# A Mamba-2 scan run between the weight tiles of z's projection

### Which function is being tuned?

```python
def mamba2_mixer(h, w_in, conv_w, conv_b, dt_bias, a_log, d_skip, norm_w, w_out):
    zxbcdt = h @ w_in                                    # 1024 -> 2048 z + 3072 xbc + 32 dt
    z, xbc, dt = jnp.split(zxbcdt, [D_INNER, D_INNER + D_XBC], axis=-1)
    xbc = jax.nn.silu(causal_depthwise_conv(xbc, conv_w, conv_b))
    xs, bmat, cmat = jnp.split(xbc, [D_INNER, D_INNER + N_SSM_GROUPS * D_STATE], axis=-1)
    dt = jax.nn.softplus((dt + dt_bias).astype(f32))
    a = -jnp.exp(a_log.astype(f32))
    y = ssd_chunked_scan(xs, dt, a, bmat, cmat) + d_skip.astype(f32)[:, None] * xs
    y = rms_norm(y * jax.nn.silu(z), norm_w)
    return y @ w_out
```

### Which lines change?

The projection is cut into ten groups of 512 columns, in the order B, C, the four groups of inputs, the four groups of z. A tile now holds 512 columns of two 128-row blocks of the weights instead of 1024 columns of one, so there are still 40 tiles with twelve matmuls each; both token blocks of a group lie in the two halves of one PSUM pair. The first two groups take turns at the start. The scan goes group by group (both chunks of a group one after the other) rather than chunk by chunk, and its steps are placed at fixed tiles: unit u goes in behind tile 21 + 2u and out behind tile 25 + 2u; ScalarE's and VectorE's shares are placed three tiles later in their own queues. z's groups all use one PSUM pair; each half is freed by its own Silu. The gating by z is now a step of its own. Six output weight tiles, instead of eight, are scaled ahead, at fixed tiles too. The five warming matmuls ahead of the first unit are gone.

```diff
-    z_s = place("z_s", [P, T, DI], f32, U_AT)
+    z_s = place("z_s", [P, 2, T, HALF], f32, U_AT)
...
-    GATED_AHEAD = 8
+    GATED_AHEAD = 6
...
-    SUNITS = [(c, g) for c in range(T) for g in range(SG)]
...
-    PROJ_GROUPS = (2, 3, 4, 0, 1)
+    SUNITS = [(c, g) for g in range(SG) for c in range(T)]
+    NU = len(SUNITS)
...
+    PROJ_COLS = (2 * DI, 2 * DI + HALF) + tuple(DI + g * HALF for g in range(SG)) + tuple(g * HALF for g in range(SG))
+    PROJ_ORDER = ([(0, 0), (1, 0), (0, 1), (0, 2), (0, 3), (1, 1), (1, 2), (1, 3)]
+                  + [(g, kp) for g in range(2, 10) for kp in range(KD // 2)])
+    PROJ_END = [max(i for i, (gi, _) in enumerate(PROJ_ORDER) if gi == g) for g in range(10)]
+    Z0 = 6
...
+    def group_pair(g):
+
+        if g >= Z0:
+            return 0, base + 3 + g - Z0
+        return g % 2, base + g // 2
+
+    def unit_pair(what, u):
+
+        return (2, base + u) if what == "a" else (1, base + 3 + u)
...
-    def conv_in_at(q):
-        return KD + 2 + 2 * q
+    CONV = (8, 9, 10, 11, 0, 1, 2, 3, 4, 5, 6, 7)
...
+    def conv_in_at(s):
+        return 6 + 2 * s
+
+    def conv_back_at(s):
+        return conv_in_at(s) + 4
+
+    def unit_in_at(u):
+        return 21 + 2 * u
+
+    def unit_out_at(u):
+        return 25 + 2 * u
...
 # SyncE: the loads
-                g, k = PROJ_GROUPS[i // KD], i % KD
-                load(no, w[k * P:(k + 1) * P, g * TW:(g + 1) * TW])
+                g, kp = PROJ_ORDER[i]
+                load(no, w[2 * kp * P:2 * (kp + 1) * P, PROJ_COLS[g]:PROJ_COLS[g] + HALF].rearrange("(h p) n -> p h n", h=2))
...
 # ScalarE
+            def z_of_group(j):
+
+                act.wait_ge(z_full, j + 1)
+                if j >= 2:
+                    act.wait_ge(y_ready, 2 * j - 2)
+                act.activation(z_s[:, j % 2, 0, :], acc[0][:, 0:HALF], ACT.Silu).then_inc(z_ready, 1)
+                act.wait_ge(w_used, spl0["proj"] + PROJ_END[Z0 + j] + 1)
+                act.activation(z_s[:, j % 2, 1, :], acc[0][:, HALF:2 * HALF], ACT.Silu).then_inc(acc_done[0], 1)
...
+                if i not in DECAYS_FIRST:
+                    conv_silu(i)
+                for u in range(NU):
+                    if i == unit_out_at(u) + LEAD and u % 2 == 0:
+                        state_out(u)
+                for u in range(NU):
+                    if i == unit_in_at(u) + LEAD:
+                        unit_decays(u)
+                if i in DECAYS_FIRST:
+                    conv_silu(i)
+                for j in range(SG):
+                    if i == PROJ_END[Z0 + j] + 2:
+                        z_of_group(j)
+                for u in range(NU):
+                    if i == PROJ_END[Z0 + u // 2] + 4 + u % 2:
+                        y_square(u)
+
+            DECAYS_FIRST = (26, 32)
...
 # VectorE
+                for u in range(NU):
+                    if i == unit_out_at(u) + LEAD:
+                        unit_out(u)
+                for u in range(NU):
+                    if i == unit_in_at(u) + LEAD:
+                        unit_in(u)
+                        unit_mid(u)
+                for u in range(NU):
+                    if i == PROJ_END[Z0 + u // 2] + 3 + u % 2 and u != NU - 2:
+                        gated_by_z(u)
+                if i in GATED_AT:
+                    gate_tile("wout", GATED_AT.index(i))
+
+            GATED_AT = (33, 35, 37, 39, 41, 43)
...
 # TensorE
-            unit_in(0)
-            unit_in(1)
-            for u in range(8):
-                unit_out(u)
-                if u < 6:
-                    unit_in(u + 2)
+            for i, (g, kp) in enumerate(PROJ_ORDER):
+                parts = [(2 * kp, 0, 0), (2 * kp + 1, 0, HALF)]
+                pairs = [group_pair(g)] * T
...
+                else:
+                    if i == 3:
+                        turned("norm2", 1)
+                    if g > Z0 and kp == 0:
+                        pe.wait_ge(z_ready, g - Z0)
+                        pairs = [(0, 0), group_pair(g)]
+                    weight_tile(spl0["proj"] + i, parts, pairs, (a_hi, a_lo), T, kp == 0, kp == KD // 2 - 1, no=raw0["proj"] + i,
+                                half_end=z_full if g >= Z0 and kp == KD // 2 - 1 else None, apart=HALF)
+                mixer_steps(i)
```

More of the change, by code:

```diff
@@ L177, in build @@
     u_pad = place("u_pad", [P, 2, 2, SEQ + TAPS], f32, S_AT)
-    cv = place("cv", [P, 2, 2, SEQ], f32, U_AT + 49152)
+    cv = place("cv", [P, 2, 2, SEQ], f32, B_AT)
     dec = place("dec", [P, 2, HG * P], f32, U_AT + 49152)
[L180 to L184, removed]
+    xd = place("xd", [P, 2, HG * SHD], f32, MOD_AT + 5 * D * 4)
+    y_tmp = place("y_tmp", [P, HG * SHD], f32, S_AT + 4160)
     w_dt = place("w_dt", [P, KD, SH], f32, F_AT)
@@ L476, in build @@
         for what, at_ in ([("dt", DT_AT), ("dt_turn", DT_TURN_AT), ("sums", SUMS_AT)]
-                          + [(("b", q), conv_back_at(q)) for q in range(CBACK)] + [(("f", q), conv_in_at(q)) for q in range(NCV)]):
+                          + [(("b", s), conv_back_at(s)) for s in range(NCV) if has_back(s)] + [(("f", s), conv_in_at(s)) for s in range(NCV)]
+                          + [(("cb", u), unit_in_at(u)) for u in range(NU)]):
             if i == at_:
@@ L481, in build @@
     cv_piece = proj_piece
-    assert n == pc0["ssd"]
+    assert n == pc0["ynorm"]
     moe_uses = [(FJ + 1) // 2, FJ // 2, 1]
-    pair_uses0 = [len([m for m in range(pr0["moe"]) if m % 3 == q]) for q in range(3)]
+    pair_uses0 = [base + 3 + SG + 1, base + 3 + NU, base + NU + 1]
     ROUND_PIECES = FIRST_PIECES + MIX_PIECES * EXPERTS + 2 * T
@@ L755, in norm_root @@
                         act.wait_ge(w_used, spl0["norm1" if n == 1 else "norm3"])
-                    rows_ = x[:, t, :] if n not in OPENED else acc[(pr0[OPENED[n]] + t) % 3][:, :]
+                    rows_ = x[:, t, :] if n not in OPENED else acc[opened_pair(OPENED[n], t)[0]][:, :]
                     act.activation(hm[:, t, :], rows_, ACT.Square, accum_out=ss[:, t:t + 1]).then_inc(ss_ready, 1)
@@ L980, in _, with rows_of_group @@
             norm(2, "norm2")
[L982 to L989, removed]
+            def rows_of_group(g):
+                q, _ = group_pair(g)
+                col = PROJ_COLS[g] - DI
+                act.wait_ge(w_used, spl0["proj"] + PROJ_END[g] + 1)
+                act.activation(xbc[:, :, col:col + HALF], acc[q][:, :].rearrange("p (t n) -> p t n", t=T), ACT.Copy).then_inc(acc_done[q], 1)
+            def z_of_group(j):
[5 more added lines that the diff above has]
+                act.activation(z_s[:, j % 2, 1, :], acc[0][:, HALF:2 * HALF], ACT.Silu).then_inc(acc_done[0], 1)
             def rows_out(c, rows_, n):
@@ L1009, in mixer_steps @@
                     act.activation(dt_e[:, :, :], dt_e[:, :, :], ACT.Ln, bias=ones[:, 0:1]).then_inc(dte_ready, 1)
-                for q in range(NCV):
-                    if q < CBACK and i == conv_back_at(q) + LEAD:
-                        c = cv_piece["b", q]
+                for s in range(NCV):
+                    q = CONV[s]
+                    if has_back(s) and i == conv_back_at(s) + LEAD:
+                        c = cv_piece["b", s]
                         b = piece(c)
@@ L1015, in mixer_steps @@
                                        ACT.Copy).then_inc(xb_done[c % 2], 1)
[L1016 to L1019, removed]
+                for s in range(NCV):
+                    if i == conv_in_at(s) + LEAD:
+                        b = piece(cv_piece["f", s])
+                        if s < 2:
                             act.wait_ge(u_ready, 1)
[L1021 to L1026, removed]
+                        act.activation(u_pad[:, s % 2, :, TAPS - 1:TAPS - 1 + SEQ], b[:, :].rearrange("p (k m) -> p k m", k=2),
+                                       ACT.Copy).then_inc(xb_done[cv_piece["f", s] % 2], 1)
@@ new lines, in mixer_steps @@
+                if i == SUMS_AT + LEAD + 2:
+                    act.wait_ge(acs_ready, 1)
+                    act.activation(acs_e[:, :, :], acs[:, 0:T, :], ACT.Exp).then_inc(acse_ready, 1)
+                    act.activation(end_e[:, :, :], end_e[:, :, :], ACT.Exp).then_inc(acse_ready, 1)
+                if i not in DECAYS_FIRST:
[3 more added lines that the diff above has]
+                        state_out(u)
@@ L1028, in unit_decays, with conv_silu @@
+            def conv_silu(i):
+                for s in range(NCV):
+                    q = CONV[s]
+                    if i == conv_in_at(s) + LEAD + 1:
+                        act.wait_ge(cv_ready, s + 1)
+                        dst = cv[:, s % 2] if q < 8 else (b_t if q < 10 else c_t)[:, 2 * (q % 2):2 * (q % 2) + 2, :]
+                        act.activation(dst, cv[:, s % 2], ACT.Silu).then_inc(cs_ready, 1)
             def unit_decays(u):
                 c, g = SUNITS[u]
-                n = ssd_pair["a", u]
@@ L1051, in _ @@
[L1051 to L1055, removed]
+                q, _ = unit_pair("y", u)
```

(160 more changed lines are left out.)

77 lines of the change are left out of this document (39 added, 38 removed).

### Where does the old version spend its time?

One profiled execution on the slowest core, in us unless ns is written; L12 is line 12 of the kernel. 1 busy time (PEld: TensorE's weight loads), 2 busy tenths in 40 slices (PEclk: granted clock), 3 DMA queues, 4 the chain that ended last, 5 costly groups with the idle time before them and its releaser, 6 DMA issues.

```text
span 1632.2 us, 24290 instructions
## 1 busy us (share of the span) xinstructions
PE 1590.3 (97%) x7469; PEld 1268.7 (78%) x7469; DVE 1375.6 (84%) x1558; ACT 1105.4 (68%) x1335; POOL 31.4 (2%) x31
## 2 busy tenths in 40 slices
PE   7989999999999989999999999999999999999998
PEld 2737887887878768788888888888888888888876
DVE  2577888886577896899899899899899899999997
ACT  2565544444455663787887887887887877878875
POOL 0000000000000000110000000000000000000300
PEclk9999999999999999999999999999999999999999
DMA  9786998884647315699999999999999998999994
GB/s 363 274 308 231 342 354 301 302 283 144 225 135 190 151 52 155 238 407 397 380 406 333 406 407 335 408 393 339 408 392 348 407 386 339 408 388 354 411 391 170
DMA packets 155258, 516.85 MB, mean 317 GB/s; under 512 B 18643, under 2 KB 21004, under 8 KB 155032
## 3 DMA queue, kind: packets, MB, share of 16 engines
q1 hardware_dynamic: 151304, 501.63, 82.4%
q0 software_dynamic: 3856, 14.16, 2.3%
HBM read 507.84 MB, written 12.09 MB: 319 GB/s over the span
## 4 chain that ended last, share of the span: by engine, by line
PE 85%; DVE 8%; ACT 3%; DMA 2%; issue 2%; SPq 0%; DVEq 0%; ACTq 0%
PE acc L1998 25%; PE acc L2005 25%; PE acc L1999 25%; DVE w_lo L1139 3%; PE xb L2385 2%; PE xb L2055 1%; DMA raw<-in_attn_w_qkv 1%; DMA raw<-in_moe_w_gu 1%; PE acc L2511 1%; DVE cv L1685 1%; PE acc L2157 1%; PE acc L1981 1%; ACT w_hi L695 1%; DMA mod<-in_square 0%; PE acc L2490 0%
## 5 line engine op out<-in xcount | busy, mean ns | idle before, releaser
L1139 DVE TENSOR_TENSOR w_lo<-raw,w_hi 128x1024 fp32r<-128x1024 f32 x832 | 990.0, 1224 | 133.5 <-ACT w_hi L695 105.2
L695 ACT ACTIVATE w_hi<-raw 128x1024 fp32r<-128x1024 f32 x832 | 865.1, 1058 | 262.8 <-PE acc L2005 232.9
L1998 PE MATMUL acc<-w_hi,g_hi 128*128 128x512 f32 x896 | 352.8, 394 | 0.0
L1999 PE MATMUL acc<-w_hi,g_lo 128*128 128x512 f32 x896 | 349.1, 390 | 0.0
L2005 PE MATMUL acc<-w_lo,g_hi 128*128 128x512 f32 x896 | 276.3, 390 | 0.2 <-DVE w_lo L1139 0.2
L2005 PEld LDWEIGHTS acc<-w_lo,g_hi 128*128 128x128 f32 x896 | 168.1, 188 | 36.2 <-DVE w_lo L1139 0.6
L1999 PEld LDWEIGHTS acc<-w_hi,g_lo 128*128 128x128 f32 x896 | 168.3, 188 | 33.8
L1998 PEld LDWEIGHTS acc<-w_hi,g_hi 128*128 128x128 f32 x896 | 168.3, 188 | 33.8
L1998 PE MATMUL acc<-w_hi,a_hi 128*128 128x512 f32 x448 | 179.2, 400 | 1.8 <-DVE a_lo L1200 0.6
L1999 PE MATMUL acc<-w_hi,a_lo 128*128 128x512 f32 x448 | 175.5, 392 | 0.0
L1998 PE MATMUL acc<-w_hi,e_hi 128*128 128x512 f32 x432 | 172.1, 398 | 0.0
(11 more groups left out here) (323 smaller groups left out, 1415.0 us busy)
## 6 DMA issues: line engine op xcount, KB each, us to landing
raw<-in_moe_w_gu SPq DMA_DIRECT2D x448, 512.0 KB, 8.0
raw<-in_moe_w_down SPq DMA_DIRECT2D x224, 512.0 KB, 5.4
raw<-in_ada_w SPq DMA_DIRECT2D x96, 512.0 KB, 6.2
raw<-in_ffn_w_gu SPq DMA_DIRECT2D x56, 512.0 KB, 6.0
raw<-in_ssm_w_in SPq DMA_DIRECT2D x40, 512.0 KB, 4.3
raw<-in_ffn_w_down SPq DMA_DIRECT2D x28, 512.0 KB, 5.2
raw<-in_ssm_w_out SPq DMA_DIRECT2D x16, 512.0 KB, 12.9
raw<-in_attn_w_qkv SPq DMA_DIRECT2D x12, 512.0 KB, 12.3
```

Source lines behind the costliest of these rows:

```text
L695: act.activation(w_hi[:, w % SPLIT, :], raw[:, no % RAW, :], ACT.Copy).then_inc(hi_ready, 1)
L1139: dve.tensor_tensor(w_lo[:, w % SPLIT, :], raw[:, no % RAW, :], r32(w_hi[:, w % SPLIT, :]), ALU.subtract).then_inc(raw_used, 1)
L1998: pe.matmul(o, l_hi[:, k, rows_], hi[:, col:col + HALF], start=new, stop=False)
L1999: pe.matmul(o, l_lo[:, k, rows_], hi[:, col:col + HALF], start=False, stop=False)
```

### How long did it take before?

| what | value |
|---|---|
| time, median of 3 runs | 1635.98 us (1634.54 to 1637.06) |
| the profiled execution: its own time / span | 1633.97 us / 1632.2 us |
| granted TensorE clock, mean | 0.993 |
| TensorE busy | 1590.3 us (97%) |
| TensorE weight load busy | 1268.7 us (78%) |
| VectorE busy | 1375.6 us (84%) |
| ScalarE busy | 1105.4 us (68%) |
| HBM traffic over the span | 319 GB/s |

### Did it help?

New time over old: 1.0022, so close to no change.

The changed kernel takes 1638.5 us (median of 12 runs, 1636.92 to 1640.22) against 1635.88 us before. The ratio is 1.0022, with a 95% interval of 1.0014 to 1.0029: a little slower, where 0.4% less had been forecast. The profiled execution has a span of 1634.5 us, against 1632.2 before.

The account below looks back on a forecast made before the run. The prediction looked to TensorE's waits around the scan and gaps in the projection, with VectorE against it: 9 + 3 = 12 us gained, 5 us of new waits, so 7 us less; 1629 us, range 1621 to 1639.

Parts of the forecast that it names:

- the idle time of the scan could be filled: Scan units: their 40 us of work go between z's weight tiles, where weight products can fill each unit's waits.
- about 9 us of waits: Between z's last projection product and the output product: 57.8 - 40 - 8.5, TensorE waiting for decays, tables, the scan's start.
- 5 us for all new waits: Projection with the scan inside it: 5 us charged for new waits for w_lo, decays and the z banks.
- 3 us given back by the projection: Projection's gaps: earlier convolutions and smaller groups may give back some 3 us.
- to fall by 7 us: Net saving forecast: 12 us possible gain less 5 us of new waits.
- VectorE's queue nearly full, w_lo late: Projection's second half: units, convolutions and splits nearly fill VectorE; in the counter-case w_lo comes late for TensorE.
- strongest counter-argument: Scan units: decay waits hold up VectorE's queue, 2 us per unit, 16 us, outweigh 12: 1640 us; slower had 0.17.
- ScalarE switches between Silu and Exp: Projection's second half: ScalarE alternates between the two functions; named beside the 5 us charge for new waits.
- closing chain: Last unit's y_tmp to first output tile: 8.5 us of short VectorE and ScalarE steps, expected to stay.

### Why was the prediction wrong?

**Main cause.** The change moved TensorE's idle time instead of filling it. Before, TensorE idled 5.1 of 49 us in the scan, which had no weight tiles, and 4.0 of 105 us in the projection from 440 us on. After, the part from 540 us on is gap-free, but in the middle of the projection, 440 to 540 us, it idles 13.6 of 100 us. Two things make it wait there. The two PSUM buffers through which transposed pieces and C times B pass are handed back too late, and ScalarE changes its table of functions (as between Silu and Exp) sixteen times where it did four times, each time with a load of 1.28 us. With the pieces read one tile earlier the kernel took 1633.47 us; with a plain copy for the convolution's Silu, and so ten table loads for sixteen, 1633.75; with both 1628.95 (0.9957 of the time before, 0.9941 to 0.9972), against 1638.5 for the change as it is. On top of that the output product starts at half clock. Its stretch is 2.5 us longer for it, which makes an even result a slower one: with three empty matmuls ahead of it the kernel took 1635.72 us, against 1635.87 for the kernel before in the same series.

**Right: the idle time of the scan could be filled.** The prediction found about 9 us of waits in 57.8 us between the projection's last product and the first output tile. Not all of this was idle time: of the 49 us to the last unit's end TensorE idled 5.1, five empty matmuls took 4.5, and sixteen products of the last unit took 3.3 us at half clock for 1.7. After the change TensorE is busy 54.44 of 54.44 us where the later units stand between z's tiles. With the pieces read early and the Silu left out the whole came to the 1629 us that had been forecast, but that is in part luck: this kernel computes less, TensorE still idles 7.2 us in its stretch to the last unit, and its output product still starts at a clock of 0.63.

**Wrong: 5 us for all new waits, and 3 us given back by the projection.** This is the step that failed. The 5 us were charged for waits for w_lo, decays and z's PSUM pairs, and of these only 0.8 us for w_lo came. In their place stood waits that the sum had at nothing: 9.9 us for the two buffers of turned pieces, and 2.9 for pieces that ScalarE copies out. The projection gave nothing back and idled 9.6 us more (13.6 against 4.0), where the sum had 5 - 3 = 2 us net. The stretch from the projection's start to the last unit was to fall by 7 us. It fell by 1.2 in the profiled execution (182.3 to 181.1); two other executions of the same code took 182.7 and 184.0 us, so no gain stands out. The prediction looked at shares of busy time of VectorE and ScalarE and not at the order of hand-backs, which could be read from the diff. Up to three pieces now share two buffers in two tiles: C times B behind tile 21 + 2u, then two turns behind tile 22 + 2u. The second of these needs the buffer of C times B, which VectorE gives back in its step of tile 24 + 2u, two tiles ahead of where TensorE stands. VectorE gets there only by way of a convolution, which waits for ScalarE.

**Wrong reason: VectorE's queue nearly full, w_lo late.** The trace after has 0.8 us of TensorE's waits on w_lo. VectorE was busy 73.9 of those 100 us, and it did the same 131.6 us of work in a stretch 7.3 us shorter once pieces were read early and the Silu was left out. Its queue was in the wrong order, not full. Of the strongest counter-argument (units hold up VectorE's queue, 1640 us) the direction was right and the victim another: the turns, not w_lo. That its time came near the measured one is luck.

**Right in kind: ScalarE switches between Silu and Exp.** The prediction named it but gave it no price of its own. Twelve more loads of 1.283 us are 15.4 us of ScalarE's queue; six of the sixteen away, by the plain copy, took 4.7 us off the time. The page "ScalarE: Activation LUTs" of the Trainium skill, section "What ACT_TABLE_LOAD costs", has 1283 ns for the load and a further 1380 ns of drain at each switch. The trace agrees with the first figure. It shows no drain: an activation ends at 492.48 us, the load runs from 492.50 for 1.28 us, and the next activation starts at 493.80.

**Left out: the output product.** The prediction let the closing chain stay at 8.5 us and all behind it unchanged. The chain took 9.5 us (+0.9), now by way of ScalarE, which splits output tiles and loads a table ahead of y's squares. The last square started at 598.49 us, 1.0 us after its input was ready, where before it started at once; that this order is the reason was read from the trace and not tried. In the 9.5 us TensorE was busy 4.81, and the granted clock was 0.67 in the first 8 us of the output product; its stretch grew from 46.5 to 49.0 us. With six empty matmuls in the gap the clock was 1.00 and the stretch 46.5 us again, but it began 1.6 us later, and the kernel took 1637.68 us. In the kernel before, the clock fell as well, but ahead of it, after TensorE had idled 3.1 us ahead of the last unit (0.62 in that unit, 0.80 in the 8.6 us tail, where VectorE set the pace, and 1.00 in the output product). The page "TensorE: Matmul & The Clock Gate" of the Trainium skill, in Part 1, calls the throttled state the default, which activity releases; these rows agree with it.

### What carries over to other kernels?

Before work is put between other work, list for each shared buffer which piece takes it, which step of which queue gives it back, and how many tiles ahead that step stands of the one who needs it; busy shares don't show this. Read a short-lived buffer early in the reader's queue, ahead of long operations that need nothing of it, and count the table switches that a new order makes. Where one obstacle taken away gives less than hoped, look for the next wait in its place and take away both before calling an engine full: here 5.0 and 4.7 us alone were 9.5 us together. And profile a stretch more than once before reading 2 us from it: the same code took 181.1 to 184.0 us here.

### What had not been expected of the hardware

The clock's drop is a cost that can move: in the kernel before it fell into the last scan unit, whose sixteen products took 3.3 us for 1.7, and into a tail where TensorE was waiting anyway; after the change the last unit ran at full clock, and a drop fell into the dense products of the output product, where it cost 2.5 us on 46.5. Empty matmuls against it have a narrow fit: six float32 ones took 5.4 us and gave the gain back as a later start, and three kept the start but, in the one execution profiled, let the clock be 0.80 in the 8 us behind them.
